# Expert weights in three sets that load from the end of the mixer, results scattered by token

## The chip, the core and the metric

The kernel runs on one NeuronCore of a Trainium2 chip (trn2), with its five engines (TensorE or PE, VectorE or DVE, ScalarE or ACT, GpSimd or POOL, and SyncE or SP, which here only issues transfers) and its 16 DMA engines. The metric is the device time of one execution in microseconds (us), as the median of several runs.

## The reference

One step of a small trunk of two layers for 128 context tokens and 256 latent tokens, 384 in all, of width 1024. Layer 0 mixes by windowed attention beside a gated recurrence, layer 1 by latent attention. Both are followed by a mixture of experts with 32 experts in 4 groups of 8; a token goes to one group and to two experts in it. All in f32.

```
def hier_moe(h, wg, bg, we, be, w_gate, w_up, w_down):
    ...
    g_prob = jax.nn.softmax((x @ wg).astype(F32) + bg.astype(F32), axis=-1)
    g_w, g_idx = lax.top_k(g_prob, 1)
    ...
    e_w, e_idx = lax.top_k(jax.nn.softmax(e_sel, axis=-1), MOE_TOP_K)
    e_w = e_w / jnp.sum(e_w, axis=-1, keepdims=True)
    ...
    for g in range(MOE_GROUPS):
        a = jax.nn.silu(jnp.einsum('nd,edf->nef', x, wg4[g])) * jnp.einsum('nd,edf->nef', x, wu4[g])
        a = a * comb[:, g, :, None].astype(a.dtype)
        y = y + jnp.einsum('nef,efd->nd', a, wd4[g]).astype(F32)
```

One expert has three matrices of 1024 x 256 f32, 3 MB; the 32 experts of a layer are 100.7 MB. The sum over two experts for each token, weighted by the router's shares, is gated and added to the residual.

## The kernel before, in words

Every engine has its own program, written out by hand in the order in which it runs; semaphores join them. Waits and transfers of one engine stand in line with its other instructions.

Dense weights pass through a ring of three slots (`RINGB`) that SP fills in the order of a list of blocks, each after the block three places ahead has been used. Both layers run: modulation and projections, the mixer, its output projection (`wout`), the router, then the experts. For the experts, ScalarE's queue writes the normalised tokens h2 to DRAM (`h2_dram`); VectorE works out from the router's logits which tokens go to which expert and at which place (`route`), with a small matmul ("slot") that turns places into lists of token rows (`IDX`).

The experts go in 16 pairs a layer (`pairs`). The pair's weights lie in one of two sets, the ring itself (set 0) and the front of the work tile W (set 1); gate and up are one transfer each, down a third, 2 MB each. Pair 0 loads when the ring is free of the last output projection, pair 1 when h2 is in DRAM; pair i after that when gate/up of pair i-2 is over (gate and up) and down of pair i-2 is (down). For each pair:

- POOL gathers the pair's token rows from `h2_dram` by `IDX` into `XG` (line 622), into one of two copies;
- TensorE turns them (`turn`, L953), ScalarE and VectorE copy them out (L1282, L1720);
- TensorE multiplies by gate and up (`gate_up`, L964), ScalarE and VectorE make the activation (L1272, L1710), TensorE turns it (`turn_act`, L972), ScalarE copies it (L1288);
- TensorE multiplies by down (`down`, L984), VectorE and ScalarE copy the result out (L1715, L1277), POOL stores it to `y_dram` as it stands, 48 rows for each of the two experts (L581).

TensorE's order in step i is gate_up(i), down(i-1), turn(i+1), turn_act(i). POOL's order is gather(i+2), store(i). All tiles between the steps have two copies.

At the end POOL waits for all stores and gathers, by row lists (`ROWI`), two rows of `y_dram` for each token, six gathers in all (L645); `combine` scales both by the token's shares, adds them, applies the gate and adds the residual (L1743 to L1746). Where an expert has more than `CAP` tokens, `every_expert` computes those in another way; the trace has no instruction of it. SP starts to load layer 1's first blocks when that branch is over and the gathers have landed.

Of the kernel before, what the change touches and what calls it, by code (L numbers as in the profile page):

```python
# [4 lines left out]
P = 128  # L5
D = 1024
DC = D // P
NT = 3
TOK = NT * P
HEADS, KVH, HD = 8, 2, 64  # L10
GH = 4
# [3 lines left out]
FF = 256  # L15
BANKS = 8
PAIRS = EXPERTS // 2
HALF = PAIRS // 2
CAP = 48
# [5 lines left out]
WORK = 25600  # L25
# [182 lines left out]
def build(nc, I, O, mod_dram, h2_dram, y_dram):  # L208
# [12 lines left out]
    with ExitStack() as ctx:  # L221
# [11 lines left out]
        RINGB = sb("RINGB", [P, RING, SLOT])  # L233
        W = sb("W", [P, WORK])
        ident = sb("ident", [P, P])
        normw = sb("normw", [P, D])
# [22 lines left out]
        modbias = cut(25088, (2, P))  # L259
        modrow = cut(25344, (2, P))  # L260

        MIX = cut(0, (NT, D))

        nwrow = cut(12288, (P,))

        ATT = cut(3072, (NT, GH, P))
        QH = cut(4608, (GH, TOK))
        LF = cut(6144, (2, GH * TOK))
        KK = cut(9216, (2, GH * TOK))
        VV = cut(12288, (NT, GH * P))  # L270
        GG = cut(13824, (NT, GH * P))
        MASK = cut(15360, (8, P), i32)
        T0 = 17280
# [6 lines left out]
        band = cut(T0 + 7552, (2, P))  # L280
        hTf = hT[:].rearrange("p c n -> p (c n)")
        P0 = [hTf[:, 1536 * i:1536 * i + 1536].rearrange("p (h n) -> p h n", h=4) for i in range(2)]
        TD = [cut(T0 + 2304, (GH * TOK,)), cut(T0 + 5888, (GH * TOK,))]
        RESET = cut(3072, (GH * TOK,))
        PT0 = [cut(3072, (NT, 4 * P)), cut(T0 + 5888, (NT, 4 * P))]
# [4 lines left out]
        KDT = cut(16384, (GH * P,))  # L290
# [6 lines left out]
        CQ = cut(3072, (NT, QR + KVR + RD))  # L297
        CACHE = cut(5088, (KVR,))
        KR = cut(5344, (KEYT, 96))
        CQT = cut(5728, (3, TOK))  # L300
        CKVT = cut(6880, (2, KEYT * P))
        VAL = cut(7904, (KEYT, MH * VD))
        Q1 = [cut(12000 + 1536 * i, (4, TOK)) for i in range(2)]
        K1 = [cut(15072 + 2048 * i, (4, KEYT * P)) for i in range(2)]
        P1 = [cut(19168 + 1536 * i, (4, TOK)) for i in range(2)]
        PT1 = [hTf[:, 1536 * i:1536 * i + 1536].rearrange("p (k n) -> p k n", k=3) for i in range(2)]
        KRT = cut(23776, (KEYT * P,))
        SQ = cut(24288, (QR,))
        qnw = cut(24672, (QR + KVR,))
        WQB = cut(3072, (3, 4 * P))  # L310

        RINGF = RINGB[:].rearrange("p s n -> p (s n)")
        WSET = [RINGF, cut(0, (3 * SLOT,))]
        XG = [cut(12288 + 1024 * i, (D,)) for i in range(2)]
        XGT = [cut(14336 + 1024 * i, (DC, P)) for i in range(2)]
        YS = [cut(16384 + 1024 * i, (D,)) for i in range(2)]
        ACTV = [cut(18432 + 256 * i, (FF,)) for i in range(2)]
        GE = [cut(18944 + 256 * i, (FF,)) for i in range(2)]
        ACTT = [cut(19456 + 256 * i, (2, P)) for i in range(2)]
        RT = cut(19968, (NT * 36 * 4,))  # L320
        COMB = cut(20400, (NT, EXPERTS))
        OVER = cut(20496, (NT, EXPERTS))
        S12 = cut(20592, (2 * NT, EXPERTS))
        SEL = cut(20784, (NT, EXPERTS))
        POS = cut(20880, (NT, EXPERTS))
        PROD = cut(20976, (2 * NT, EXPERTS))
        LOHI = cut(21168, (8, 2 * NT))
        PROD4 = cut(21216, (4, 2 * NT * EXPERTS))
        OHLO = cut(21216, (2 * NT, P))
        OHHI = cut(21984, (2 * NT, PAIRS))  # L330
        SEL2 = cut(22112, (NT, EXPERTS))
        IDX = cut(22080, (PAIRS,), i32)
        ROWI = cut(22096, (2 * NT,), i32)
        FULL = cut(22106, (1,), i32)
        FULLF = cut(22107, (1,))
        YG = cut(0, (2 * NT, D))

        YACC = cut(0, (NT, D))
        EE = cut(3200, (2, TOK))
        AT = cut(5000, (2, 2, TOK))  # L340
# [11 lines left out]
        ktab = sb("ktab", [P, P + PAIRS + 2 * EXPERTS + NT])  # L352
# [25 lines left out]
        xg_cleared = sem("xg_cleared")  # L378
# [7 lines left out]
        pair_gu_in = [sem(f"pair_gu_in{i}") for i in range(2)]  # L386
        pair_dn_in = [sem(f"pair_down_in{i}") for i in range(2)]
        gathered = [sem(f"gathered{i}") for i in range(2)]
# [82 lines left out]
        def gu_slot(q):  # L471
            return RINGB[:, q, :].rearrange("p (g c n) -> p g c n", g=2, c=DC)

        def dn_slot(q):
            return RINGB[:, 2, q * 2048:q * 2048 + 2048].rearrange("p (c n) -> p c n", c=2)

# [4 lines left out]
        def pair_dn(sset):  # L481
            return WSET[sset][:, 8192:12288].rearrange("p (e n) -> p e n", e=2)

# [8 lines left out]

        def over_pairs(eng, step):

            with eng.Fori(0, HALF - 1) as k:
                for j in range(2):
                    step(2 * k + 1 + j, (1 + j) % 2)

        @block.sync
        def _(sp):  # L500
# [16 lines left out]
            def pairs(layer):  # L517
                B = PAIRS * layer

                def load_pair(i, q):  # L520

                    def part(name):
                        if isinstance(i, int):
                            return I[name][layer, 2 * i:2 * i + 2]
                        return I[name][layer, bass.ds(2 * i, 2)]
# [1670 lines left out]
```

## Time and profile before

| | |
|---|---|
| median of 3 runs | 1354.54 us (1350.1 to 1358.19) |
| the profiled execution | 1356.8 us |
| its span, first to last instruction | 1355.0 us |
| PE busy | 1010.3 us (75%) |
| DVE, ACT, POOL busy | 438.0, 236.8, 124.4 us |
| DMA traffic | 321.69 MB, mean 237 GB/s over the span |
| mean granted clock of TensorE | 0.87 |

The profile is one execution. A chain of work that ended last is followed back from the last instruction: at each step to what released it. "PE 54%, DMA 26%, DVE 13%" are its shares of the span, and the largest pieces are `PE bank L728` (dense projections, 23%), `DMA W<-in_moe_w_up` (22%) and `PE bank L964` (gate and up, 12%). A row of the timeline has start, length, engine, line, operation, out<-in and, in brackets, the idle time before it and what ended it. A DMA's row on an issuing engine is the issue alone; its landing is given apart.

### The profile page before, as it was taken

How to read it: one execution, taken by the hardware profiler on the slowest of the kernel's cores; microseconds unless marked ns; L12 is line 12 of the kernel's file. 1: busy time of each engine (PE TensorE's matmuls, PEld its weight loads, DVE VectorE, ACT ScalarE, POOL GpSimd, SP SyncE). 2: the span in 40 equal slices, each digit the busy share in tenths (PEclk: the TensorE clock that was granted, in tenths of full speed). 3: DMA queues.
4: the chain of work that ended last, by engine and by line, in shares of the span. 5: the costliest groups of instructions: out<-in, count | busy, mean ns of one | idle time of the engine just before them, and what ended most of it. 6: DMA issues, size and time to landing. Idle time of an engine off the chain costs nothing.

```text
span 1355.0 us, 14559 instructions
## 1 busy us (share of the span) xinstructions
PE 1010.3 (75%) x5638; PEld 552.5 (41%) x5638; DVE 438.0 (32%) x966; ACT 236.8 (17%) x512; POOL 124.4 (9%) x183
## 2 busy tenths in 40 slices
PE   2699999847797577887775399999966677777740
PEld 2355546646654322222222254668452222222210
DVE  1227105478824211100110637785242111111105
ACT  2025003132113011100111212223120111111101
POOL 4000000000000011101111300000000111111011
PEclk9799999977899599888888599899976889998875
DMA  9637545744505599999994820002075999999943
GB/s 297 253 126 248 208 169 174 286 149 144 185 0 215 219 365 395 393 380 394 397 395 157 301 81 0 1 22 104 0 275 227 357 367 398 388 378 374 392 163 119
DMA packets 81255, 321.69 MB, mean 237 GB/s; under 512 B 7441, under 2 KB 11025, under 8 KB 56369
## 3 DMA queue, kind: packets, MB, share of 16 engines
q1 hardware_dynamic: 66048, 281.00, 54.8%
q0 software_dynamic: 13376, 35.13, 7.7%
q10 hardware_dynamic: 1776, 4.81, 0.9%
q8 instruction: 37, 0.61, 0.2%
q14 instruction: 18, 0.14, 0.0%
HBM read 309.07 MB, written 18.14 MB: 241 GB/s over the span
## 4 chain that ended last, share of the span: by engine, by line
PE 54%; DMA 26%; DVE 13%; issue 3%; ACT 2%; SPq 1%; POOL 0%; ACTq 0%; DVEq 0%; POOLq 0%
PE bank L728 23%; DMA W<-in_moe_w_up 22%; PE bank L964 12%; PE bank L984 5%; PE bank L815 2%; PE bank L836 2%; PE bank L754 2%; PE bank L1088 2%; PE bank L736 2%; DMA X<-in_x_sample 1%; PE bank L863 1%; DVE W L2004 1%; DMA RINGB<-in_mod_w 1%; DMA W<-y_dram,W 1%; DVE W L1744 1%
## 5 line engine op out<-in xcount | busy, mean ns | idle before, releaser
L964 PE MATMUL bank<-W 128*64 128x512 f32 x512 | 142.3, 719 | 81.5 <-DMA W<-in_moe_w_up 80.4
L728 PE MATMUL bank<-RINGB,hT 128*128 128x512 f32 (+3 forms) x480 | 186.2, 548 | 3.4 <-DVE hT L1485 1.8
L964 PE MATMUL bank<-RINGB,W 128*64 128x512 f32 x512 | 128.2, 659 | 40.7 <-DMA RINGB<-in_moe_w_up 37.8
L1710 DVE TENSOR_TENSOR W<-bank,W 128x256 f32<-128x256 f32 x32 | 13.6, 424 | 392.7 <-ACT W L1272 392.7
L728 PEld LDWEIGHTS bank<-RINGB,hT 128*128 128x128 f32 x480 | 92.0, 194 | 92.8 <-issue 80.2
L964 PEld LDWEIGHTS bank<-W 128*64 128x64 f32 x512 | 42.6, 165 | 170.1 <-issue 99.0
L964 PEld LDWEIGHTS bank<-RINGB,W 128*64 128x64 f32 x512 | 38.9, 151 | 119.4 <-issue 76.0
L581 POOL DMA_DIRECT2D y_dram<-W x64 | 33.9, 532 | 482.9 <-DVE W L1715 482.9
L1272 ACT ACTIVATE W<-bank 128x256 f32<-128x256 f32 x32 | 12.3, 384 | 370.9 <-PE bank L964 370.9
L728 PE MATMUL bank<-hT,RINGB 128*128 128x384 f32 x192 | 65.3, 503 | 5.9 <-DVE hT L1841 5.2
L1088 PE MATMUL bank<-W 128*128 128x128 f32 x168 | 35.0, 398 | 34.1 <-DVE W L2004 33.0
L984 PE MATMUL bank<-W 128*64 128x512 f32 x256 | 57.7, 593 | 1.1 <-ACT W L1288 1.1
L736 PE MATMUL bank<-ident,W 128*128 128x128 f32 x144 | 24.9, 340 | 44.4 <-DVE W L1474 40.2
L984 PE MATMUL bank<-RINGB,W 128*64 128x512 f32 x256 | 57.7, 592 | 0.0
L754 PE MATMUL bank<-RINGB,cond 128*32 128x128 f32 x1536 | 48.6, 280 | 7.7 <-DMA RINGB<-in_mod_w 6.5
L953 PE MATMUL bank<-ident,W 128*128 128x128 f32 x256 | 38.6, 296 | 16.3 <-DMA W<-h_dram,W 10.4
L728 PEld LDWEIGHTS bank<-hT,RINGB 128*128 128x128 f32 x192 | 37.5, 197 | 32.6 <-DVE hT L1841 5.5
L1715 DVE COPY W<-bank 128x512 f32<-128x512 f32 x32 | 22.1, 692 | 85.9 <-PE bank L984 85.9
L953 PEld LDWEIGHTS bank<-ident,W 128*128 128x128 f32 x256 | 32.2, 196 | 41.1 <-issue 29.4
L815 PE MATMUL bank<-W 96*128 96x384 f32 (+3 forms) x144 | 44.4, 447 | 4.5 <-ACT W L1249 2.3
L1088 PEld LDWEIGHTS bank<-W 128*128 128x128 f32 x168 | 33.0, 303 | 36.0 <-DVE W L2004 34.6
L754 PEld LDWEIGHTS bank<-RINGB,cond 128*32 128x32 f32 x1536 | 41.9, 112 | 12.7 <-DMA RINGB<-in_mod_w 6.9
(290 smaller groups left out, 1211.3 us busy)
## 6 DMA issues: line engine op xcount, KB each, us to landing
RINGB<-in_mod_w SPq DMA_DIRECT2D x24, 2048.0 KB, 9.5
RINGB<-in_moe_w_gate SPq DMA_DIRECT2D x16, 2048.0 KB, 17.7
RINGB<-in_moe_w_up SPq DMA_DIRECT2D x16, 2048.0 KB, 22.4
RINGB<-in_moe_w_down SPq DMA_DIRECT2D x16, 2048.0 KB, 11.7
W<-in_moe_w_gate SPq DMA_DIRECT2D x16, 2048.0 KB, 16.1
W<-in_moe_w_up SPq DMA_DIRECT2D x16, 2048.0 KB, 21.5
W<-in_moe_w_down SPq DMA_DIRECT2D x16, 2048.0 KB, 13.5
RINGB<-in_even_w_in SPq DMA_DIRECT2D x6, 2048.0 KB, 12.4
```

Of the source, the lines that this page charges most:

```text
L581: pool.dma_start(out, src).then_inc(s, 16)
L728: last = nc.tensor.matmul(out, lhs(c), rhs(c), start=(c == 0), stop=(c == chunks - 1))
L736: last = nc.tensor.transpose(b[:, j * P:(j + 1) * P], MIX[:, t, c * P:(c + 1) * P], ident[:])
L754: last = nc.tensor.matmul(out[32 * j:32 * j + 32, 0:P], cond[:, c, :], w[:, c, j * P:(j + 1) * P], start=(c == 0), stop=(c == DC - 1))
L815: last = nc.tensor.matmul(o, q, k, start=True, stop=not masked)
L836: last = nc.tensor.matmul(out[:, h * 64:(h + 1) * 64], pt[:, i, h * P:(h + 1) * P], v, start=(i == 0), stop=(i == len(kts) - 1))
L953: last = nc.tensor.transpose(banks[c // 4][:, (c % 4) * P:(c % 4 + 1) * P], XG[q][:, c::DC], ident[:])
L964: last = nc.tensor.matmul(banks[2 + q][64 * e:64 * e + 64, :], XGT[q][:, c, CAP * e:CAP * e + 64], w[:, e, :, c, :], start=(c == 0), stop= ...
L984: last = nc.tensor.matmul(banks[5 + n][64 * e:64 * e + 64, :], ACTT[q][:, c, 64 * e:64 * e + 64], w[:, e, c, n * 512:(n + 1) * 512], start ...
L1088: last = nc.tensor.matmul(out[:, h * P:(h + 1) * P], LK[lv % 2][:, at:at + P], LE[lv % 2][:, at:at + P], start=True, stop=True)
L1710: v.tensor_tensor(ACTV[q], banks[2 + q][:, FF:2 * FF], GE[q], ALU.mult).then_inc(act_made, 1)
L1715: v.tensor_copy(YS[q][:, 0:512], banks[5][:, :]).then_inc(y_copied["v"], 1)
```

## The change

- **Places.** The ring and the work tile become one tile, `ARENA`. Expert weights have three sets of 12288 elements a partition: the front of W, the next part of W, and the ring. The two W sets overlap tiles of the mixer, whose data have new places, and so have the routing tables: they lie in the layer's first gate tile (`GATE[:, 0]`), which also holds the result buffers `YS`.
- **Loads.** VectorE signals `mixer_done` when the last mixed tile is there. SP then loads pairs 0 and 1, and pair 2 when the ring is free of the output projection; from pair 3 on, gate and up wait for gate/up of pair i-3, down for down of pair i-3.
- **One copy** each of `XG`, `XGT`, `GE`, `ACTV` and `ACTT` where there were two. `YS` keeps two.
- **Scatter.** The slot matmul gives the share beside the token row. The copies out of PSUM multiply by the share, and POOL scatters each row to `y_dram[layer]`, of shape (2, 384, 1024), at the place of its token (`PUT`), rows without a token being left out. `CAP` is 64, a list has 128 places.
- **Clearing.** Since not every row need be written, POOL fills both result tensors with zeros (3 MB each) in layer 0's projections.
- **Results back.** SP waits for the scatters and loads three plain transfers of 1 MB; `combine` adds the two rows without scaling. SP loads the first three blocks of layer 1 ahead of that, when the down projections of 15 pairs are over.
- The final norm's weights move to a place that is free at the end and load behind the last scatter; `every_expert` uses other places.

```
@@ sync, pairs
-                    if not (isinstance(i, int) and i < 2):
-                        sp.wait_ge(gu_filled, B + i - 1)
+                    q = i % SETS
...
+                    if i >= SETS:
+                        sp.wait_ge(gu_filled, B + i - SETS + 1)
...
+                    if i >= SETS:
+                        sp.wait_ge(y_filled, B + i - SETS + 1)
...
-                sp.wait_ge(block_used, first1 if layer == 0 else len(blocks))
-                load_pair(0, 0)
-
-                sp.wait_ge(h2_out, 48 * (layer + 1))
-                load_pair(1, 1)
...
+                sp.wait_ge(mixer_done, layer + 1)
+                sp.wait_ge(y_cleared, 32)
+                for i in range(PAIRS):
+                    if i == SETS - 1:
+                        sp.wait_ge(block_used, first1 if layer == 0 else len(blocks))
+                    load_pair(i)
+
+            def results_back(layer):
+
+                for q in range(2):
+                    sp.wait_ge(y_out[q], 16 * PAIRS // 2 * (layer + 1))
+                for t in range(NT):
+                    sp.dma_start(YG[:, t::NT, :], y_dram[layer].rearrange("j (t p) d -> t p j d", p=P)[t]).then_inc(y_back[t], 16)
...
             pairs(0)
+            sp.wait_ge(y_filled, PAIRS - 1)
+            for n in range(first1, first1 + RING):
+                load(n)
+            results_back(0)
             every_expert(0)
-            sp.wait_ge(experts_over, 1)
-            sp.wait_ge(y_back[NT - 1], 32)
-            for n in range(first1, len(blocks)):
+            for n in range(first1 + RING, len(blocks)):
                 load(n)
@@ gpsimd, pairs
-                emptied_now(pool, ("proj", layer, 1, 2))
-                for q in range(2):
-                    nc.gpsimd.memset(XG[q], 0.0).then_inc(xg_cleared, 1)
...
+                def gather(i):
+
+                    if i:
+                        pool.wait_ge(xt_filled, B + i)
+                    pool.indirect_dma_start(XG, None, h2_dram, bass.IndirectOffsetOnAxis(ap=IDX[:, i:i + 1], axis=0),
+                                            bounds_check=TOK - 1, oob_is_err=False).then_inc(gathered, 16)
+
+                def scatter(i):
                     pool.wait_ge(y_copied["v"], B + i + 1)
                     pool.wait_ge(y_copied["a"], B + i + 1)
-                    for e in range(2):
-                        dma(y_dram[i, CAP * e:CAP * e + CAP], YS[q][64 * e:64 * e + CAP], y_out[q])
...
+                    pool.indirect_dma_start(y_dram[layer].rearrange("j t d -> (j t) d"),
+                                            bass.IndirectOffsetOnAxis(ap=PUT[:, i:i + 1], axis=0), YS[i % 2], None,
+                                            bounds_check=2 * TOK - 1, oob_is_err=False).then_inc(y_out[i % 2], 16)
+
+                gather(0)
+                gather(1)
                 for i in range(PAIRS):
-                    if i + 2 < PAIRS:
-                        gather(i + 2, i % 2)
-                    store(i, i % 2)
...
+                    if i:
+                        scatter(i - 1)
+                        if i + 1 < PAIRS:
+                            gather(i + 1)
+                scatter(PAIRS - 1)
...
+            pool.wait_ge(zero_made, 1)
+            for layer in range(2):
+                dma(y_dram[layer].rearrange("j (t p) d -> p (j t) d", p=P), ZERO.unsqueeze(1).to_broadcast([P, 2 * NT, D]), y_cleared)
@@ tensor, pairs
+                turn(0)
+                for i in range(PAIRS):
+                    gate_up(i)
+                    if i:
+                        down(i - 1)
+                    if i + 1 < PAIRS:
+                        turn(i + 1)
+                    turn_act(i)
+                down(PAIRS - 1)
@@ vector, pairs and combine
-                    v.tensor_copy(YS[q][:, 0:512], banks[5][:, :]).then_inc(y_copied["v"], 1)
...
+                    v.tensor_scalar(YS[i % 2][:, 0:512], banks[5][:, :], SHARE[:, i:i + 1], None, ALU.mult).then_inc(y_copied["v"], 1)
...
-                link(v.tensor_scalar(y1, y1, LOHI[:, 3, t:t + 1], None, ALU.mult))
-                link(v.scalar_tensor_tensor(out=y1, in0=y2, scalar=LOHI[:, 3, NT + t:NT + t + 1], in1=y1, op0=ALU.mult, op1=ALU.add))
+                link(v.tensor_tensor(y1, y1, y2, ALU.add))
...
+                dve.wait_ge(to_pe, fed[0])
+                dve.sem_inc(mixer_done, 1)
```

POOL in the expert loop of layer 0, before: W<-h_dram is a gather, y_dram<-W a store; `xt_filled` counts turns, `y_copied` the copies of a pair's result.

```order
L622 DMA W<-h_dram,W 96x1024 [waits idx_ready,h2_out,xg_cleared]
L622 DMA W<-h_dram,W 96x1024
L622 DMA W<-h_dram,W 96x1024 [waits xt_filled]
L581 DMA y_dram<-W 48x1024 [waits y_copied_a,y_copied_v]
L581 DMA y_dram<-W 48x1024
L622 DMA W<-h_dram,W 96x1024 [waits xt_filled]
```

The same place after the change, where y_dram<-GATE,ARENA is a scatter.

```order
L632 DMA ARENA<-h_dram,ARENA 128x1024 [waits idx_ready,h2_out]
L632 DMA ARENA<-h_dram,ARENA 128x1024 [waits xt_filled]
L638 DMA y_dram<-GATE,ARENA 768x1024 [waits y_copied_a,y_copied_v]
L632 DMA ARENA<-h_dram,ARENA 128x1024 [waits xt_filled]
L638 DMA y_dram<-GATE,ARENA 768x1024 [waits y_copied_a,y_copied_v]
```

Three gathers stood ahead of the first store and now two stand ahead of the first scatter, so the gather behind the first result was that of pair 3 and is that of pair 2.

SP at the start of layer 0's experts, before; the `block_used` of the first row is that of the last output projection.

```order
L530 DMA RINGB<-in_moe_w_gate 128x2x2048 [waits block_used]
L530 DMA RINGB<-in_moe_w_up 128x2x2048
L535 DMA RINGB<-in_moe_w_down 128x2x2048
L530 DMA W<-in_moe_w_gate 128x2x2048 [waits h2_out]
L530 DMA W<-in_moe_w_up 128x2x2048
L535 DMA W<-in_moe_w_down 128x2x2048 [waits gathered0]
```

SP there after the change.

```order
L537 DMA ARENA<-in_moe_w_gate 128x2x2048 [waits y_cleared,mixer_done]
L537 DMA ARENA<-in_moe_w_up 128x2x2048
L541 DMA ARENA<-in_moe_w_down 128x2x2048
L537 DMA ARENA<-in_moe_w_gate 128x2x2048
L537 DMA ARENA<-in_moe_w_up 128x2x2048
L541 DMA ARENA<-in_moe_w_down 128x2x2048
L537 DMA ARENA<-in_moe_w_gate 128x2x2048 [waits block_used]
L537 DMA ARENA<-in_moe_w_up 128x2x2048
L541 DMA ARENA<-in_moe_w_down 128x2x2048
L537 DMA ARENA<-in_moe_w_gate 128x2x2048 [waits gu_filled]
```

Two pairs now stand ahead of the wait for the ring, and three ahead of the first wait for a used set.

## Rows read from the trace of the kernel before

**Rows 1.** Busy time of each engine by stretch; the first line names the columns.

```profile
core 0: us, PE busy (x) PEld busy (x) DVE busy (x) ACT busy (x) POOL busy (x), PEclk, DMA share, GB/s
155.00:200.00 45.00, 43.73 (x234) 22.88 (x233) 7.72 (x22) 3.16 (x6) 0.00 (x1) 1.00 0.65 233
372.00:420.00 48.00, 46.77 (x127) 24.09 (x128) 15.50 (x25) 6.87 (x17) 0.00 (x0) 0.93 0.00 0
486.00:737.00 251.00, 191.02 (x828) 70.22 (x826) 26.38 (x44) 27.09 (x59) 28.91 (x43) 0.88 0.95 368
```

**Rows 2.** Chain that ended last, in order of time: start, length, what; both expert loops.

```profile
464.30 8.77 PE bank L964 x32
...
482.12 3.45 PE bank L984 x16
486.62 20.65 DMA W<-in_moe_w_up
...
516.77 3.46 PE bank L984 x16
...
551.27 3.46 PE bank L984 x16
...
727.98 3.45 PE bank L984 x16
732.40 3.67 PE bank L984 x16
...
1051.86 3.45 PE bank L984 x16
...
1079.52 10.06 PE bank L964 x32
...
1306.84 3.67 PE bank L984 x16
```

**Rows 3.** Timeline of one step of layer 0's expert loop.

```profile
585.08 3.60 PE L984 MATMUL bank<-RINGB,W 128*64 128x512 f32 x16
...
588.72 0.37 SPq L535 DMA_DIRECT2D RINGB<-in_moe_w_down  x1
...
589.76 0.42 SPq L530 DMA_DIRECT2D W<-in_moe_w_up  x1
...
589.93 1.06 POOL L581 DMA_DIRECT2D y_dram<-W  x2 [15.45 <-DVE W L1715]
...
591.29 1.00 POOL L622 DMA_INDIRECT W<-h_dram,W  x1 [0.30 <-issue]
```

**Rows 4.** Tile h_dram, one gather at 464.3, then all 32: issue, landing.

```profile
L622 POOL DMA_INDIRECT W<-h_dram,W x1: 957/957/957, 464.3 to 464.3; - x1
...
DMA to landing us min/median/max: 8.1/8.1/8.1
...
L622 POOL DMA_INDIRECT W<-h_dram,W x32: 952/1002/1025, 457.7 to 1273.7; - x32
...
DMA to landing us min/median/max: 3.7/10.5/12.3
```

**Rows 5.** Timeline, the first turn of layer 0.

```profile
461.58 1.95 PE L953 MATMUL bank<-ident,W 128*128 128x128 f32 x8 [5.48 <-DMA W<-h_dram,W]
```

**Rows 6.** Timeline behind layer 0's loop; DMA landings on the page; line 1691 of the routing.

```profile
737.21 1.00 POOL L581 DMA_DIRECT2D y_dram<-W  x2 [3.63 <-DVE W L1715]
...
748.67 0.75 DVE L1743 TENSOR_SCALAR W<-W 128x1024 f32<-128x1024 f32 x1 [11.89 <-DMA W<-y_dram,W]
749.46 1.28 DVE L1744 SCALAR_TENSOR_TENSOR W<-W 128x1024 f32<-128x1024 f32 x1
...
y_dram<-W POOLq DMA_DIRECT2D x64, 192.0 KB, 7.2
...
out<-W POOLq DMA_DIRECT2D x1, 1024.0 KB, 5.0
...
L1691 DVE TENSOR_SCALAR W<-ktab,W x12: 284/286/289, 451.0 to 1021.9; 128x16 f32<-128x16 f32 x12
```

More of the change, by code:

```diff
@@ L307, in build @@
[L307 to L317, printed above, removed]
@@ new lines, in build @@
+        XG = cut(2 * SET, (D,))
+        XGT = cut(2 * SET + 1024, (DC, P))
+        GE = cut(2 * SET + 2048, (FF,))
+        ACTV = cut(2 * SET + 2304, (FF,))
+        ACTT = cut(2 * SET + 2560, (2, P))
+        TAB = 2 * SET + 3072
+        OVER = cut(TAB, (NT, EXPERTS))
+        IDX = cut(TAB + 96, (PAIRS,), i32)
+        PUT = cut(TAB + 112, (PAIRS,), i32)
+        SHARE = cut(TAB + 128, (PAIRS,))
+        FULL = cut(TAB + 144, (1,), i32)
+        FULLF = cut(TAB + 145, (1,))
+        SEL2 = cut(TAB + 160, (NT, EXPERTS))
@@ L338, in build @@
+        POS = temp(816, NT, EXPERTS)
+        CODE = temp(912, 4, PAIRS)
+        LOHI = temp(1104, 8, 2 * NT)
+        PROD4 = temp(1152, 4, 2 * NT * EXPERTS)
+        OHLO = temp(1152, 2 * NT, P)
+        YS = [GATE[:, 0, q, :] for q in range(2)]
+        YG = cut(SET, (2 * NT, D))
+        normw = cut(SET + 2 * NT * D, (D,))
         YACC = cut(0, (NT, D))
-        EE = cut(3200, (2, TOK))
-        AT = cut(5000, (2, 2, TOK))
+        EE = cut(3072, (2, TOK))
+        AT = cut(3840, (2, 2, TOK))
@@ L482, in pair_dn, with loads_of @@
             return WSET[sset][:, 8192:12288].rearrange("p (e n) -> p e n", e=2)
+        def loads_of(layer, i):
+            return layer * len(range(i % SETS, PAIRS, SETS)) + i // SETS + 1
         def at_least(eng, semaphore, value):
@@ L691, in _ @@
             router(1)
+            for q in range(2):
+                pool.wait_ge(y_out[q], 16 * PAIRS // 2)
             spread_gate(1, 0)
+            pool.wait_ge(experts_over, 1)
             dma(qnw[:, 0:QR], I["mla_qnorm_w"][0:1, :].to_broadcast([P, QR]), l1params_in)
@@ L938, in assign @@
                 for j in range(2 * NT):
-                    last = nc.tensor.matmul(out[:, 0:PAIRS], OHLO[:, j, :], OHHI[:, j, :], start=(j == 0), stop=(j == 2 * NT - 1))
+                    last = nc.tensor.matmul(out[:, 0:2 * PAIRS], OHLO[:, j, :], OHHI[:, j, :], start=(j == 0), stop=(j == 2 * NT - 1))
                 last.then_inc(bank_filled, 1)
@@ L983, in down @@
                             for e in range(2):
[L984 removed]
+                                last = nc.tensor.matmul(banks[5 + n][64 * e:64 * e + 64, :], ACTT[:, c, 64 * e:64 * e + 64],
                                                         w[:, e, c, n * 512:(n + 1) * 512], start=(c == 0), stop=(c == 1))
                     last.then_inc(y_filled, 1)
[L988 to L1002 removed]
+                turn(0)
[7 more added lines that the diff above has]
+                down(PAIRS - 1)
             def every_expert(layer):
@@ L1297, in pairs @@
-                copy_x(0, 0)
-                gate_exp(0, 0)
-                copy_x(1, 1)
-                copy_act(0, 0)
-                over_pairs(act, step)
-                gate_exp(PAIRS - 1, 1)
-                copy_y(PAIRS - 2, 0)
-                copy_act(PAIRS - 1, 1)
-                copy_y(PAIRS - 1, 1)
+                copy_x(0)
+                for i in range(PAIRS):
+                    gate_silu(i)
+                    if i:
+                        copy_y(i - 1)
+                    if i + 1 < PAIRS:
+                        copy_x(i + 1)
+                    copy_act(i)
@@ L1619, in route @@
                 L = cols(0, 36)
+                for par in range(2):
+                    dve.wait_ge(modrow_out[par], 32 * 4)
                 emptied_now(dve, ("router", layer, 2))
@@ L2159, in _constants @@
     row = np.concatenate([np.arange(P), np.arange(PAIRS), CAP * (e % 2), e // 2])
[L2160 removed]
+    out["k_tab"] = np.concatenate([np.broadcast_to(row, (P, row.size)), s + P * np.arange(2 * NT)[None] + 1], 1).astype(np.float32)
     ropeT = np.zeros((P, 2 * P), np.float32)
```

318 lines of the change are left out of this document (134 added, 184 removed).

## Prediction

> **What bounds the kernel now.** I read the busy time by stretch first, then the chain of work that ended last, then one step of the expert loop in order of time, and last the landings of the gathers. The stretch table [rows 1] shows that layer 0's expert loop (486 to 737 us) runs with the DMA engines 0.95 busy at 368 GB/s, while in the 48 us before the routing (372 to 420) the DMA share is 0.00. The reader is to see a stage that waits for weights beside a hole in which nothing is loaded. The chain says the same [rows 2]: a down projection, some 20 us of a moe_w_up load, a gate/up, a down projection, and so on, in both layers. Two pairs of experts are 12.58 MB, and the chain takes 34.5 us for them (a down projection at 516.77, the next but one at 551.27), so a pair costs **17.3 us** now. The expert loops hold 482 to 736 and 1052 to 1310 us, 38% of the span.
>
> **What the change takes away.** Sets 0 and 1 are loaded in the hole from about 375 us, set 2 from 421 us, so three pairs and not two are in place when the routing ends. If weights stayed the limit, that would be one pair less to wait for in each layer, plus the overlap.
>
> **What it adds: a loop through the gather.** XG, XGT, ACTV and ACTT have one copy now, so gather(i+1) can't be issued before turn(i), and POOL issues it behind scatter(i-1). That scatter waits for both copies of the result, they for down(i-1), and down(i-1) stands behind gate_up(i) on TensorE. The next thing on TensorE is turn(i+1), which waits for that very gather. In the kernel before, the gather behind store(i-1) was that of pair i+2, with a whole step (17.3 us) to land. Now nothing but the gather itself stands between down(i-1) and turn(i+1): no weights, no matmul, since turn_act(i) and gate_up(i+1) come behind. So from step 1 to step 14 each step is a closed circle, and its price P is a sum of rows:
> - turn to the start of gate/up: 461.58 to 464.30 = 2.72 us [rows 2, 5], which holds the eight transposes on a cold TensorE (1.95) and the copy out; the activation's two transposes fit beside the copy.
> - gate/up: 8.77 at the loop's start and 10.06 after a long wait [rows 2]. TensorE's granted clock falls to half in those waits (0.88 on the mean of the stretch [rows 1]), and it will wait some 11 us in every step here, so I take **9.4**, with 8.77 and 10.06 as ends.
> - down: 3.60 [rows 3], directly behind.
> - down's end to POOL's first store: 585.08 + 3.60 = 588.68 to 589.93, 1.25 us [rows 3]; the copies, now with the share as a factor, lie in it.
> - the scatter's issue on POOL: no row has one. The two stores took 1.06 together, an indirect gather 1.00 [rows 3]; ends 0.53 and 1.00, and I take 1.0, as it too reads a list of rows. Then 0.30 to the gather's start.
> - the gather's landing, from its start: 8.1 us for the one issued at 464.3 beside weight loads with no store ahead, a median of 10.5 for all 32, nearly all of which have two stores ahead [rows 4]. The scatter moves the rows that hold a token (768 choices over 16 pairs, 48 on the mean) and not 96, so the value is nearer to the first: **8.8**, ends 8.1 and 10.5. It won't land as on idle queues: when down ends, SP issues the down weights of one pair and gate and up of the next (588.72 to 589.76 [rows 3]), and after the change the same three transfers, 6.29 MB, leave at the same moment. At 368 GB/s they last 17 us, longer than the gather.
>
> P = 2.72 + 9.4 + 3.60 + 1.25 + 1.0 + 0.3 + 8.8 = **27.1 us** against 17.3; with all low ends 25.3, with all high ends 29.4. A pair's weights need 17 us of these, so the third set never runs dry and gives nothing back.
>
> **The sum.** The first two steps stay, since pairs 0 and 1 waited for no weights before either. Layer 0: the first down ends at 482.12 + 3.45 = 485.57; 14 circles of 27.1 are 379.4; the last activation and down take the 4.64 us from 731.43 to 736.07 [rows 2]. That makes 869.6, 133.5 us later than before. Layer 1: 1051.86 + 3.45 + 379.4 + 4.64 = 1439.35, against 1306.84 + 3.67 = 1310.51 [rows 2]: 128.8 later.
> - Routing: six more comparisons for the shares and four more small operations behind the slot matmul, less two before it. At about 0.2 us a step of the chain (0.286 each, overlapping [rows 6]) that is +1.6 us a layer, all on the path, +3.2.
> - Combine: two scalings (0.75 and 1.28 [rows 6]) become one addition, which I price at the larger: 0.75 less for each of three tiles in two layers, -4.5.
> - Results back: before, 736.07 to 748.67 (store at 737.21, wait, six gathers [rows 6]), 12.6 us. After: 1.15 to the scatter, 3.7 to 8.1 for its landing (from the gathers [rows 4]), some 0.6 for SP, and the first plain megabyte at 5.0 [rows 6]: 10.5 to 14.9, taken at no change. In layer 0, three blocks of layer 1's weights go ahead on SP's queue, under the last down and the scatter.
> - Clearing the two result tensors writes 6.3 MB from POOL's queue at about 155 us. There TensorE is 97% busy and DMA 0.65 [rows 1], with blocks loaded up to three ahead: bounds 0 and 17 us (all of it at 368 GB/s on the path), taken as 0. A gain is excluded, it only adds traffic.
> - The wait for the clearing on SP, and the end-of-mixer signal: 0; both are over by then. The removed clearing of XG lay under the projection: 0.
>
> Against the profiled run's 1356.8 us (span 1355.0 and 1.8 around it): 1356.8 + 133.5 + 128.8 + 3.2 - 4.5 = 1617.8. That run is 2.3 us over the median of the three, so I say **1615 us** for it. All 28 circles at the low or the high end give 1565 and 1679.
>
> **Rivals.**
> 1. *The gather lands as on idle queues.* If the weights of a step have left before, or don't crowd the gather, it lands in 3.7 us [rows 4], or some 4.0. P is 22.3, 28 x 4.8 = 134 less: **1481**. Against it: SP's issue at the same moment as POOL's, above. The Trainium skill, "DMA: Bandwidth & Descriptors", section "Anatomy of one DMA — SWDGE (gpsimd) path", gives such a DMA as about 2.0 us and its bytes at 436 GB/s; by it 48 rows of 4 KB would land in an estimated 2.45 us and the sum would be about 1437. The trace agrees on the order of size only for a gather with little beside it (3.7), not for the median (10.5).
> 2. *Faster: the gather is not in the circle.* If POOL could issue gather(i+1) without the wait behind scatter(i-1), the weights would bound again, with three pairs in place. Then 13 pairs, 81.8 MB at 368 GB/s, follow from 473 us and end at 695, the loop some 17 us later (a gate/up of 9.4, a down of 3.45 and the 4.64): 23 to 24 a layer less, **1307**. The point from which it decides is P = 17.6 ((731.43 - 485.57) / 14); even cold-free matmuls and a 3.7 us landing leave P near 19, so this needs the order of POOL's instructions to be other than I read it.
> 3. *Scatter and gather in series.* If the gather's rows move only when the scatter's are written (7.2 for a store [rows 6], then 8.1, less 1.3 between the issues: 14.0), P is 32.3 and the time **1761**.
> 4. *It doesn't do what it says*: set 2 could come late, since it waits for the ring. That costs nothing while P is over 17.3, so it moves no time.
>
> **How the numbers follow.** Forecast 0.78, rival 1 0.08, rival 2 0.05, rival 3 0.09. The range takes the forecast's own ends with the clearing's 17 us above and a little of either neighbour: 1540 to 1700, which holds the 0.78 and the near part of rivals 1 and 3. All but rival 2 are slower by far more than 0.5%, about what a measurement of this kernel tells from no change: faster 0.05, same 0.01, slower 0.94.
>
> **What would show it.** In the profile after: TensorE's transposes of XG waiting for the gather in each of 28 steps, some 11 us each; no wait for weights but at the start; POOL's pairs of scatter and gather 27 us apart; the DMA share of the loop near 0.65 and the hole at 372 us filled. A period near 17 us with TensorE waiting for moe_w_up would show me wrong altogether; a period of 22 would put the fault at the landing, one of 32 at the scatter.

## The result, and the profile after

The changed kernel takes **1620.07 us** (median of 4 runs, 1611.87 to 1622.26) against 1352.32 us for the kernel before in the same session: a ratio of **1.1987**, with a 95% interval of 1.1945 to 1.2028. It is 268 us slower. The profiled execution took 1611.87 us, of which the span is 1609.6.

The stages, read from the chain of waits of either kernel (for before the chain of [rows 2], with the start of layer 1's first projection from a further step of it, 774.02):

| stage | before, us | after, us | difference | forecast |
|---|---|---|---|---|
| start to the end of the first down projection, layer 0 | 485.6 | 493.7 | +8.1 | +1.6 |
| from there to the end of the last down, layer 0 | 250.5 | 376.0 | +125.5 | +133.5 |
| to the first projection of layer 1 (results back, combine) | 38.0 | 43.7 | +5.8 | -2.25 |
| to the end of the first down, layer 1 | 281.3 | 279.7 | -1.6 | +1.6 |
| to the end of the last down, layer 1 | 255.2 | 379.65 | +124.45 | +128.8 |
| to the end of the span | 44.5 | 36.9 | -7.6 | -2.25 |

So 250 of the 254.6 us by which the two profiled spans differ lie in the two expert loops. (The medians differ by 268: the profiled execution of the kernel after is the shortest of its four, that of before lies 4.5 us over its median.) This is the chain of the kernel after, in order of time (start, length, what), at the start and at the end of layer 0's loop; it answers to [rows 2]:

```profile
490.19 3.46 PE bank L992 x16
495.25 1.02 POOL y_dram L638
496.57 10.26 DMA ARENA<-h_dram,ARENA
506.87 1.99 PE bank L961 x8
509.63 7.54 PE bank L972 x32
517.17 3.46 PE bank L992 x16
...
544.35 3.46 PE bank L992 x16
...
817.69 3.46 PE bank L992 x16
824.35 5.82 DMA ARENA<-h_dram,ARENA
...
840.97 3.46 PE bank L992 x16
847.29 3.40 DMA ARENA<-h_dram,ARENA
...
861.47 3.46 PE bank L992 x16
```

The loads of moe_w_up, which stood in every second step before, are gone from the loop. In their place stands the circle: down projection (L992), the scatter on POOL (L638), the gather's landing, the transposes (L961), gate/up (L972), and the next down projection. From 517.17 to 544.35 it takes 27.18 us, from 490.19 to 817.69 (12 steps) 27.29 each; the last two take 23.28 and 20.50. In layer 1 it is 27.58 each, and 23.52 and 20.43.

The timeline of one step of the kernel after, which answers to [rows 3] (start, length, engine, line; in brackets how long the engine sat idle before, and what ended that):

```profile
571.27 3.60 PE L992 MATMUL bank<-ARENA 128*64 128x512 f32 x16
...
574.91 0.37 SPq L541 DMA_DIRECT2D ARENA<-in_moe_w_down  x1
...
575.84 0.47 SPq L537 DMA_DIRECT2D ARENA<-in_moe_w_up  x1
...
576.48 1.00 POOL L638 DMA_INDIRECT y_dram<-GATE,ARENA  x1 [24.77 <-DVE GATE L1716]
...
577.78 1.01 POOL L632 DMA_INDIRECT ARENA<-h_dram,ARENA  x1 [0.30 <-issue]
...
588.45 1.97 PE L961 MATMUL bank<-ident,ARENA 128*128 128x128 f32 x8 [13.58 <-DMA ARENA<-h_dram,ARENA]
...
591.21 7.71 PE L972 MATMUL bank<-ARENA 128*64 128x512 f32 x32 [0.36 <-DVE ARENA L1720]
```

SP issues the next weights (L541, L537) just ahead of that. POOL stands 24.77 us in front of the scatter, and the gather, which needs nothing of the scatter, leaves only when that is issued. TensorE is idle for 13.58 us from the down's end to the gather's landing. The groups of the page that are costliest in waiting say that this is the whole loop, not this step (busy us in total, mean ns | idle us before them, and what ended it):

```profile
L961 PE MATMUL bank<-ident,ARENA 128*128 128x128 f32 x256 | 61.4, 417 | 363.5 <-DMA ARENA<-h_dram,ARENA 357.9
...
L638 POOL DMA_INDIRECT y_dram<-GATE,ARENA x32 | 31.9, 997 | 733.6 <-DVE GATE L1716 682.0
```

TensorE waited 357.9 us for gathers, in 29 waits: 12.3 us each on the mean. The busy time by stretch, which answers to [rows 1] (start and end, length, PE, PEld, DVE, ACT and POOL busy, TensorE's clock, DMA share, GB/s):

```profile
372.00:420.00 48.00, 44.54 (x158) 25.22 (x157) 18.49 (x29) 9.31 (x24) 0.00 (x0) 0.96 0.64 263
500.00:860.00 360.00, 185.41 (x790) 75.18 (x792) 24.95 (x40) 26.13 (x54) 26.13 (x26) 0.75 0.57 226
588.50:591.20 2.70, 2.35 (x10) 1.95 (x10) 0.69 (x1) 0.74 (x2) 0.00 (x0) 0.50 0.99 422
591.20:598.80 7.60, 7.59 (x34) 2.55 (x36) 0.00 (x0) 0.13 (x1) 0.00 (x0) 0.91 0.20 82
```

The change does what it says: the hole before the routing moves 263 GB/s where it moved 0. But the loop behind it moves 226 GB/s where it moved 368. It was a stage that waited for weights, and is one in which the weights wait. The last two lines are the transposes and the gate/up of the step above: after the wait TensorE's granted clock is 0.50 of full speed, which is its 1.2 GHz level, and in the gate/up it is 0.91 on the mean, so most of that runs at 2.4 GHz again.

Last, the gathers, by the tile they read (issue in ns, then the time to the landing), for all 32; this answers to [rows 4]:

```profile
L632 POOL DMA_INDIRECT ARENA<-h_dram,ARENA x32: 1007/1014/1085, 465.7 to 1550.5; - x32
...
DMA to landing us min/median/max: 3.3/10.2/11.2
```

The last one of layer 0, at 847.29 in the chain above, landed in 3.40 us.

### The profile page after: what moved, and what is told of

It is laid out like the page before. It is cut to its first block, busy times and chain, and to the rows that moved or that the text cites. A ratio compares the mean times of both kernels' runs of the same rounds, so it can differ in the third digit from the quotient of the medians.

```text
span 1609.6 us, 14066 instructions
## 1 busy us (share of the span) xinstructions
PE 1026.3 (64%) x5638; PEld 570.5 (35%) x5638; DVE 438.1 (27%) x973; ACT 239.6 (15%) x512; POOL 109.4 (7%) x137
## 4 chain that ended last, share of the span: by engine, by line
PE 57%; DMA 22%; DVE 13%; issue 4%; POOL 2%; ACT 2%; ACTq 0%; DVEq 0%; POOLq 0%; SPq 0%; PEldq 0%
PE bank L736 19%; DMA ARENA<-h_dram,ARENA 17%; PE bank L972 16%; PE bank L992 7%; PE bank L961 4%; PE bank L823 2%; PE bank L844 2%; POOL y_dram L638 2%; PE bank L762 2%; PE bank L1090 2%; DVE ARENA L1720 1%; DVE GATE L1716 1%; PE bank L744 1%; DMA ARENA<-y_dram 1%; DMA ARENA<-in_even_w_in 1%
## 5 line engine op out<-in xcount | busy, mean ns | idle before, releaser
L961 PE MATMUL bank<-ident,ARENA 128*128 128x128 f32 x256 | 61.4, 417 | 363.5 <-DMA ARENA<-h_dram,ARENA 357.9
L972 PE MATMUL bank<-ARENA 128*64 128x512 f32 x1024 | 253.8, 652 | 12.4 <-DVE ARENA L1720 12.4
L736 PE MATMUL bank<-ARENA,hT 128*128 128x512 f32 (+3 forms) x480 | 188.2, 553 | 8.8 <-DMA ARENA<-in_even_w_in 5.7
L961 PEld LDWEIGHTS bank<-ident,ARENA 128*128 128x128 f32 x256 | 49.1, 218 | 389.9 <-DMA ARENA<-h_dram,ARENA 376.9
L972 PEld LDWEIGHTS bank<-ARENA 128*64 128x64 f32 x1024 | 76.5, 153 | 173.9 <-issue 149.1
L736 PEld LDWEIGHTS bank<-ARENA,hT 128*128 128x128 f32 x480 | 92.5, 195 | 99.6 <-issue 81.2
L992 PE MATMUL bank<-ARENA 128*64 128x512 f32 x512 | 115.3, 593 | 1.3 <-ACT ARENA L1291 1.3
L638 POOL DMA_INDIRECT y_dram<-GATE,ARENA x32 | 31.9, 997 | 733.6 <-DVE GATE L1716 682.0
L736 PE MATMUL bank<-hT,ARENA 128*128 128x384 f32 x192 | 65.0, 501 | 5.9 <-DVE hT L1837 5.2
L736 PE MATMUL bank<-ARENA 128*128 128x384 f32 (+2 forms) x192 | 60.6, 545 | 2.7 <-DVE ARENA L2082 1.8
L992 PEld LDWEIGHTS bank<-ARENA 128*64 128x64 f32 x512 | 35.9, 137 | 74.3 <-issue 72.7
L744 PE MATMUL bank<-ident,ARENA 128*128 128x128 f32 x144 | 25.9, 350 | 49.9 <-DVE ARENA L1471 45.8
L762 PE MATMUL bank<-ARENA,cond 128*32 128x128 f32 x1536 | 51.3, 290 | 4.5 <-DMA ARENA<-in_mod_w 3.2
L1274 ACT ACTIVATE ARENA<-bank 128x256 f32<-128x256 f32 x32 | 12.3, 384 | 249.4 <-PE bank L972 249.4
L762 PEld LDWEIGHTS bank<-ARENA,cond 128*32 128x32 f32 x1536 | 44.0, 117 | 10.2 <-issue 4.8
## 6 DMA issues: line engine op xcount, KB each, us to landing
ARENA<-in_even_w_in SPq DMA_DIRECT2D x6, 2048.0 KB, 12.7
```

The costliest lines, as they stand in the source:

```text
L638: pool.indirect_dma_start(y_dram[layer].rearrange("j t d -> (j t) d"), bass.IndirectOffsetOnAxis(ap=PUT[:, i:i + 1], axis=0), YS[i % 2], None,
L736: last = nc.tensor.matmul(out, lhs(c), rhs(c), start=(c == 0), stop=(c == chunks - 1))
L744: last = nc.tensor.transpose(b[:, j * P:(j + 1) * P], MIX[:, t, c * P:(c + 1) * P], ident[:])
L762: last = nc.tensor.matmul(out[32 * j:32 * j + 32, 0:P], cond[:, c, :], w[:, c, j * P:(j + 1) * P], start=(c == 0), stop=(c == DC - 1))
L961: last = nc.tensor.transpose(banks[c // 4][:, (c % 4) * P:(c % 4 + 1) * P], XG[:, c::DC], ident[:])
L972: last = nc.tensor.matmul(banks[2 + i % 2][64 * e:64 * e + 64, :], XGT[:, c, 64 * e:64 * e + 64], w[:, e, :, c, :], start=(c == 0), stop=( ...
```

## The experiments

My theory was the prediction's: the order of two instructions on POOL's queue (scatter(i-1) ahead of gather(i+1), with one copy of XG) closes a loop through down, scatter and gather; no other part of the change costs more than a few us in comparison. The rivals to it were that the single copies of XG and the activations cost time in whatever order, that three sets of weights cost something (traffic, or set 2's wait for the ring), and that the indirect scatter itself is dear. Behind those stood the small terms that I had taken as zero: the results' way back and the clearing.

**Scatter and gather in the other order.** The kernel after with two lines exchanged on POOL; nothing else is touched, and XG still has one copy.

```diff
                 for i in range(PAIRS):
                     if i:
-                        scatter(i - 1)
                         if i + 1 < PAIRS:
                             gather(i + 1)
+                        scatter(i - 1)
```

> The changed kernel with one swap on POOL: gather(i+1) is issued ahead of scatter(i-1) and not behind it. One copy of XG, three sets and the scatter stay. Theory (the circle through the order of POOL): gather(i+1) now leaves when turn(i) is over and has gate/up and down, some 11 us, to land in 8 to 10.5, so TensorE's wait for it (358 us in all) falls below 40 us, the period goes from 27.1 to the weights' 17 us, and the time is 1300 to 1345 us. Rival (one copy of XG is what costs, whatever the order): the period stays over 24 us and the time over 1540. Rival (the other single copies of XGT, ACTV, ACTT bound next): a period of 19 to 22, 1370 to 1470 us.

Measured: **1289.21 us** (1283.83 to 1293.24), ratio 0.9534 (0.9468 to 0.9599) against 1347.02 for the kernel before. That is some 330 us less than after and better than I had expected. Its chain in layer 0's loop:

```profile
603.03 8.78 PE bank L972 x32
611.81 3.45 PE bank L992 x16
616.20 34.70 DMA ARENA<-in_moe_w_up
...
659.82 3.45 PE bank L992 x16
```

The reader is to see that the weights are back in the chain. Gathers stand in it only in the first steps (504.79 and 543.31 in this layer), where the weights are in place already. From 611.81 to 659.82 lie three pairs: 16.0 us a pair. The gathers land no sooner (two lines of the answer on their tile):

```profile
  PE bank L961: 12.4, 8
...
DMA to landing us min/median/max: 3.3/9.9/11.4
```

A median of 9.9 us, as against 10.2, but TensorE's transposes waited for them 12.4 us in 8 waits in the whole kernel, where after they waited 357.9. A landing of 10 us costs nothing when a gate/up and a down projection stand beside it. So the closed circle, and not the price of a scatter, a gather or a single copy, makes the kernel slower.

**The same circle in the kernel before.** There POOL issues gather(i+2) and then store(i), so that a gather never stands behind the store that waits for the last down projection. Here store(i) goes first, and turn(i+2), which TensorE has directly behind down(i), needs what is queued behind it. Two sets of weights, plain stores, two copies of XG, all as before.

```diff
+                    store(i, i % 2)
                     if i + 2 < PAIRS:
                         gather(i + 2, i % 2)
-                    store(i, i % 2)
```

> The kernel before with one swap on POOL: store(i) is issued ahead of gather(i+2) and not behind it. Two sets, two copies of all tiles, stores and row gathers stay. Theory (the order alone makes the circle): turn(i+2) waits behind down(i), its copies, its stores and the gather, so 14 steps a layer take 27 us and the time is 1590 to 1640 us. Rival (it takes the single copies, the scatter or the three sets): within 2% of 1352 us.

Measured: **1625.57 us** (1623.01 to 1633.63), ratio 1.2051 (1.1964 to 1.2137). One exchanged pair of lines makes the tuned kernel as slow as the changed one. The chain of it reads like that of the kernel after:

```profile
478.33 3.45 PE bank L984 x16
483.03 0.81 POOL y_dram L581 x2
484.58 10.70 DMA W<-h_dram,W
...
506.77 3.46 PE bank L984 x16
```

From 478.33 to 506.77 the circle takes 28.4 us, and TensorE waited for gathers 375.5 us in 29 waits. Both directions are thus shown: undoing the order in the changed kernel takes the loss away, making it in the kernel before brings it.

**Results loaded ahead of layer 1's blocks.** SP starts three blocks of layer 1 under the last down projection and only then the results; here the results go first.

```diff
-            sp.wait_ge(y_filled, PAIRS - 1)
+            results_back(0)
             for n in range(first1, first1 + RING):
                 load(n)
-            results_back(0)
```

> The changed kernel, but SP loads the results of layer 0 ahead of layer 1's first three weight blocks and not behind them. Theory (the blocks crowd the last scatter and stand ahead of the results in SP's queue): the last scatter lands in some 3.5 and not 8.8 us, the first result in some 5 and not 14.0, and the 43.7 us from the last down of layer 0 to the first projection of layer 1 become 31 to 34: 1606 to 1612 us. Rival (the projection then waits for its weights): the 43.7 us stay or grow.

Measured: 1606.31 us (1600.3 to 1616.93), ratio 1.188 (1.1799 to 1.1961; it overlaps that of the kernel after, so the time alone does not show a gain). The end of layer 0's loop in its chain, and below it the same place in the kernel after:

```profile
874.16 3.68 PE bank L991 x16
879.41 3.43 DMA y_dram<-GATE,ARENA
883.83 16.08 DMA ARENA<-y_dram
...
914.20 13.89 PE bank L735 x48
```

```profile
865.97 3.68 PE bank L992 x16
871.22 8.80 DMA y_dram<-GATE,ARENA
880.50 14.04 DMA ARENA<-y_dram
...
913.38 13.56 PE bank L736 x48
```

The last scatter lands in 3.43 us and not 8.80, as expected: the blocks stood in its way. The two pieces of results are not the same transfer: the 16.08 is the third of the three megabytes, the 14.04 the second (so is the 14.0 of the expectation). Transfer by transfer, the first megabyte landed in 6.5 us and not 9.7, where I had expected about 5, and the third took 16.1 in both. With the blocks behind them on SP, and POOL's loads for layer 1 (the router's tables, a 1 MB gate tile), the results still share the DMA engines. From the last down's end to the first projection it is 36.4 us, where the kernel after has 43.7 and 31 to 34 were expected. The tail was half understood.

**No clearing.** The kernel after without the two clearings of y_dram.

```diff
-            pool.wait_ge(zero_made, 1)
-            for layer in range(2):
-                dma(y_dram[layer]..., ZERO..., y_cleared)
...
-                sp.wait_ge(y_cleared, 32)
```

> The changed kernel without the clearing of the two result tensors and without SP's wait for it; with the inputs used every row is written by a scatter. Theory (the clearing's 6.3 MB delay a block of the input projection): the wait for even_w_in at 148 us goes, the first gate/up starts at some 464 and not 471.9 us, and the time falls by 8, to about 1612 us. Rival (routing or the early expert loads delay the loop's start): the start stays at 472.

Measured: 1602.75 us (1592.95 to 1615.54), ratio 1.1844 (1.1759 to 1.193). The chain at that place, first without the clearing, then in the kernel after:

```profile
146.49 15.43 DMA ARENA<-in_even_w_in
161.97 20.88 PE bank L732 x48
...
185.68 20.85 PE bank L732 x48
```

```profile
148.13 18.89 DMA ARENA<-in_even_w_in
167.06 23.64 PE bank L736 x48
...
193.51 20.85 PE bank L736 x48
```

The pieces of even_w_in are the load of a block from its issue to its landing; the projection below each, the second here, uses it. TensorE's own wait for it is shorter, as the page of the kernel after says:

```profile
L736 PE MATMUL bank<-ARENA,hT 128*128 128x512 f32 (+3 forms) x480 | 188.2, 553 | 8.8 <-DMA ARENA<-in_even_w_in 5.7
```

It waited 5.7 us there, and 2.2 without the clearing; the projection behind that took 23.64 and 20.88 us, with a granted clock of 0.78 and 1.00 at 167 to 180 us.

The third projection (the last row of either chain) starts at 185.68 and not at 193.51. Over all profiles, the five with the clearing at this place (after, and the first, third, fifth and sixth experiment) start it at 192.0 to 195.5, the four without (before, the second, this one and the last) at 183.4 to 186.6. So the clearing costs 5 to 12 us there, 9 on the mean (193.7 less 184.8), where I had taken 0. The ratio fell by 0.0143, some 19 us, with intervals a hair apart (1.193 and 1.1945); the profiled span, 1613.7 us, is 4 us longer than that of the kernel after, but TensorE ran at a lower clock in its attention (last section). That is also why the first gate/up starts at 473.50 us and not at the 464 that I had expected. What the rest of the 19 us is stays open.

**When the loads start.** The first experiment's kernel with the loads of all three sets, and not of the third alone, waiting for the ring of the mixer's blocks: the hole at 372 us is a hole again.

```diff
-                    if i == SETS - 1:
+                    if i == 0:
                         sp.wait_ge(block_used, first1 if layer == 0 else len(blocks))
```

> e1 (gather ahead of scatter), but the loads of pairs 0 and 1 wait for the ring to be free like that of pair 2, some 50 us later. Theory (the third set is the gain, the early start is not): from the ring's freeing to the first turn there are 48 us, enough for 18.9 MB at 393 GB/s, so the first gate/up starts at most 3 us later and the time is that of e1 within 0.5%, 1283 to 1297 us. Rival (the hole that is filled is the gain): 10 to 17 us more a layer, 1310 to 1323.

Measured: 1293.07 us (1287.94 to 1304.8), ratio 0.9553 (0.9495 to 0.9611), against 0.9534 with the early start. The loop of layer 0 takes 214.25 us (508.67 to 722.92), against 212.8. The first gather landed in 8.11 us beside the late loads (3.30 in the first experiment). The first gate/up starts 7.9 us later (487.63 against 479.75), where I had expected at most 3: the gather is 4.8 of that, and 3.3 lie ahead of the third projection. The head start that gave the change its name is worth no more than can be measured here.

**How many sets.** The first experiment's kernel with two sets and no wait for the ring.

```diff
-SETS = 3
+SETS = 2
...
-                    if i == SETS - 1:
-                        sp.wait_ge(block_used, first1 if layer == 0 else len(blocks))
```

> e1 with two sets and not three: pair i waits for gate/up and down of pair i-2, both sets load at the mixer's end. Theory (the third set keeps the queue filled): a pair more is loaded inside the loop, 16 us a layer, and the rate falls from 394 GB/s toward the 368 of the kernel before, 1 us a pair: 1320 to 1350 us. Rival (the smaller traffic of the scatter is the gain, 48 rows for 96): the rate stays at 394 and the time is 1289 to 1300 us.

Measured: 1340.97 us (1319.57 to 1486.32; too scattered for an interval). The profiled execution took 1338.05 us. Layer 0's loop takes 237.5 us in it, layer 1's 237.3 (1061.60 to 1298.91), where three sets take 212.8 and 213.6 and the kernel before took 250.5 and 255.2.

In its chain down projections stand at 597.03 and, two pairs on, at 630.83, which is 16.9 us each. The third set thus gives 24.7 and 23.7 us in the loops, and one part of it is shown: a pair costs 16.0 us and not 16.9 once the weights bound, as the loop moves 394 GB/s and not 383 (597 to 735 us here). That one pair more in place at the loop's start makes up the rest is likely, but was not taken apart. The two profiled spans are 44.8 us apart, and the loops' 48.4 are more than all of it. The rival, that the scatter's smaller traffic is the whole gain, is out: the shortest run here (1319.57) is longer than the longest with three sets (1293.24). But with two sets the loops are still 13.0 and 17.9 us shorter than in the kernel before, and what gives that is not shown; the smaller traffic may.

**All of it mended.** The first experiment's kernel with the results ahead of layer 1's blocks; layer 1's router tables and first gate tile moved on POOL to behind the last of layer 1's mixer parameters, out of the results' way; and the clearing, one tensor each, just ahead of the two state outputs at about 300 us, where the DMA engines have room.

```diff
-            pool.wait_ge(zero_made, 1)
-            for layer in range(2):
-                dma(y_dram[layer]..., ZERO..., y_cleared)
...
+            pool.wait_ge(zero_made, 1)
             for d in range(2):
+                dma(y_dram[d]..., ZERO..., y_cleared)
                 pool.wait_ge(out_ready, 2 + d)
...
-            router(1)
-            for q in range(2):
-                pool.wait_ge(y_out[q], 16 * PAIRS // 2)
-            spread_gate(1, 0)
...
+            router(1)
+            for q in range(2):
+                pool.wait_ge(y_out[q], 16 * PAIRS // 2)
+            spread_gate(1, 0)
             spread_gate(1, 1)
```

> e1 with three more edits: layer 0's results ahead of layer 1's first weights on SP, layer 1's router weights and gate tile after the latent cache on POOL, the clearing at about 300 us. Theory (POOL's gate tile and SP's blocks crowd the results; the clearing delays even_w_in): the first result of layer 0 lands in some 6 and not 12.7 us, the last down of layer 0 to layer 1's first projection falls from 42.3 to 30 to 34 us, the first gate/up comes some 6 us earlier: 1268 to 1280 us. Rival (the results are slow for what they are, and the clearing costs the same wherever it is): 1285 to 1292 us.

Measured: **1265.9 us** (1261.59 to 1267.47), ratio 0.9368 (0.9316 to 0.9421), against 1350.54 for the kernel before: the fastest of all, and a little better than expected. Of the 31.7 us by which its profiled span is shorter than the first experiment's, some 9 are TensorE's clock in the attention (last section), which none of the three edits is shown to set. The end of layer 0's loop in its chain:

```profile
692.75 3.68 PE bank L990 x16
...
701.99 5.22 DMA ARENA<-y_dram
...
730.03 13.74 PE bank L734 x48
```

The 5.22 is the first megabyte, and the third lands in 9.2 us, against 6.5 and 16.1 with the results ahead of the blocks alone, so what I moved on POOL had crowded them too. (In the first experiment the first took 9.0; the 12.7 of the expectation was its second.) The tail is 33.6 us, against 42.3 in the first experiment and 38.0 before. The third projection starts at 183.79, as in the kernels without the clearing, and from there to the first gate/up it takes 277.3 us, as before the change (277.7), so the 6.3 MB now lie under other work.

## Why the prediction was right, point by point

The forecast was 1615 us, the kernel took 1620. The mechanism is the one named, and the two exchanges of order show it. That the numbers lie so near is in part luck: the six stages of the table miss their forecasts by 3 to 8 us each, two of them upward and four downward, and 6 us are left of that. By the steps:

- **The circle.** Forecast 27.1 us, measured 27.29 while there are weights to load. The terms, from the timeline and chain above, over the twelve circles of layer 0: turn to gate/up 2.75 (2.72 forecast), gate/up 7.4 to 7.9 (9.4), down 3.60 (3.60), down's end to the scatter 1.6 (1.25), scatter's issue 1.0 (1.0), to the gather 0.3 (0.3), landing 10.1 to 11.2 (8.8). Two terms were mis-sized, and by luck they cancel: gate/up by -1.7 on the mean and the landing by +1.6. I took gate/up from steps behind long waits for weights [rows 2], as I thought the clock would stay low; it is back within the gate/up (0.91), where the gate/up of 9.45 us at 507.32 in the kernel before had 0.75.
- **The landing.** I took it nearer to 8.1 than to 10.5 since half as many rows go ahead of it. That reason was wrong. With the scatter just ahead and no loads beside it, a gather lands in 3.4 us (the last of layer 0); with loads beside it, in 10. What it waits for is the weights, not the scatter's rows. The Trainium skill's "DMA: Bandwidth & Descriptors", section "Anatomy of one DMA — SWDGE (gpsimd) path", by which a gather of 48 rows of 4 KB is an estimated 2.45 us, agrees on the order of size with the 3.4 alone, and not with the 10. Rival 1 (landing as on idle queues) holds for the last step of each loop; rival 3 (scatter and gather in series) for none.
- **All circles alike.** I counted 14 of 27.1. The last two have no weights left to load beside them and took 23.28 and 20.50: the mean is 26.5 ((861.47 + 3.46 - 490.19 - 3.46) / 14). The last two are 10.4 us less than forecast and the other twelve 2.3 more, which makes the 8 us by which layer 0's loop is shorter. That it ends at 869.65, where the forecast had 869.6, is luck: it starts 8.1 us late. The profile of before could have told it: the trace showed 3.7 for a gather with little beside it [rows 4].
- **The clearing.** Taken as 0 with 17 as the upper bound; it costs about 9. The row I leaned on, DMA at 0.65 with TensorE 97% busy [rows 1], was a mean over 45 us. Within it, in the kernel before, the block of the second projection was issued at 149.33, landed after 12.3 us and was used at 162.93: it had 1.3 us to spare. Beside the clearing it takes 18.89 (the chain above).
- **The results' way back.** Taken as no change in both layers, priced at 12.6 before and 10.5 to 14.9 after. From the last down to the first combining instruction it takes 20.3 us in layer 0 (869.65 to 889.91), where the scatter landed in 8.80 and the first megabyte in 9.7, and 10.3 in layer 1 (1572.74 to 1583.04, against 13.0 before), where they took 3.32 and 5.24; the other 4.9 of the 7.6 us that layer 1's last stage gained lie behind that. I had named the blocks ahead on SP's queue, but priced them at nothing; POOL's own loads I had not named.
- **Routing, combine.** From the last eight transposes of hT on TensorE (L900 before, L908 after) to the first gather's issue it takes 1.5 us more in layer 0 (25.8, 24.2) and 1.2 in layer 1 (25.7, 24.6), where 1.6 was forecast. The rest of the 8.1 us up to the first down lies ahead of the third projection, which starts at 193.51 and not 186.59. From the first combining instruction to layer 1's first projection it takes 23.5 us and not 25.4: -1.9, forecast -2.25.
- **Rival 2's price.** The order that I had given 0.05 is the first experiment, and there it can be judged: 23 to 24 us a layer less was too little, the loops are 37.7 and 41.6 shorter. I had kept 368 GB/s for the weights, the mean of a loop in which the DMA engines were 0.95 busy. With the order mended the loop moves 394 GB/s (560 to 710 us of the first experiment, with the DMA engines 0.94 busy).

What would have shown it: 29 waits for the gather of 12.3 us (28 of some 11 forecast), POOL's pairs 27 us apart (522.21 to 549.38 is 27.2), no wait for moe_w_up, the hole filled, all as said. The DMA share, forecast near 0.65, is 0.63 in layer 0's circles with loads (486 to 818 us); the 0.57 of the table above takes in the last two, which have few.

## What to carry to other kernels

On an engine's queue, as on POOL's here, an instruction that waits holds every one behind it: before two steps are written in a row there, ask what each waits for, and whether the second feeds what the first waits for one turn later. If so, the loop's period is the sum of everything around that circle, however many buffers of weights stand ready; and the repair is an exchange of two lines, not a buffer. A transfer's landing time is to be read from rows with the same traffic beside it, and a 10 us landing is free where two matmul steps cover it and 10 us a step where nothing does.

## What was not expected of the hardware

TensorE's granted clock in layer 0's attention differs between kernels in which the instructions up to there are the same. The stretch from 221 to 240 us, in the kernel after and then in the first experiment:

```profile
221.00:240.00 19.00, 18.63 (x163) 12.94 (x163) 11.56 (x32) 8.78 (x37) 1.10 (x2) 1.00 0.41 142
```

```profile
221.00:240.00 19.00, 19.00 (x43) 9.81 (x43) 6.27 (x18) 4.72 (x21) 0.00 (x0) 0.51 0.29 109
```

The clock is 1.00 (2.4 GHz) in the one and 0.51 (1.2 GHz) in the other; the counts of matmuls can't be compared, as 64 small ones (L762) fall into the first stretch alone. From the third projection's start to the start of the last group of line 844 it takes 76.7 us in the one (193.51 to 270.23) and 86.0 in the other (192.19 to 278.23): 9 us, as much as the clearing. It is 76.7 in all profiles where the clock was kept and 86.0 to 86.1 in all where it fell. The clock was 1.00 there in the profiles of before, after, the second and the last experiment, and fell in those of the first, third, fourth, fifth and sixth. A TensorE that had waited before might seem the cause: its wait for even_w_in ahead of the second projection was 6.2 to 8.2 us in four of the five that fell, 0.7 in the last experiment, and there was none before and in the second. But after had 5.7 and kept its clock, and the kernel without the clearing had 2.2 and lost it, so it stays open. A few us ahead of the expert loops can therefore not be read from where two profiles start the loop, only stage by stage, as was done for the clearing.
